# Attention steps of a two-block transformer: column sums, rotations and gates issued on TensorE after the transposes and weighted sums of their step

## The diff under test

Three pieces of code in TensorE's loop over the steps move, unchanged, behind the transposes and the weighted sum of the same step. In the piece that stays, local names are renamed so that the moved ones still see the spare slot. No other engine's program changes.

```diff
-        if s in STAT_AT1:
-            kind, n = STAT_AT1[s]
-            B.clear(*d)
-            w.wait_ge(*done("qk_square", l, kind, n))
-            w.wait_ge(*done("landed_consts"))
-            sums(e, D, m["consts"][:, C_BLOCK:C_BLOCK + P], K.w1, T1).then_inc(*did("qk_stat", l, kind, n))
-            B.emptied(d, ("qk_var", l, kind, n))
-        if s in ROT_AT1:
...
-        if s in GATE_AT1:
...
         if s in SUBSTAT:
             h = SUBSTAT.index(s)
-            D, d = (K.psum[2], (4, 5)) if h >= 2 else (D, d)
-            B.clear(*d)
+            S, b = (K.psum[2], (4, 5)) if h >= 2 else (D, d)
+            B.clear(*b)
...
         if s - 3 in UNIT_AT1[l]:
...
         if s - 4 in UNIT_AT1[l]:
...
+        if s in STAT_AT1:
+            kind, n = STAT_AT1[s]
+            B.clear(*d)
+            w.wait_ge(*done("qk_square", l, kind, n))
+            w.wait_ge(*done("landed_consts"))
+            sums(e, D, m["consts"][:, C_BLOCK:C_BLOCK + P], K.w1, T1).then_inc(*did("qk_stat", l, kind, n))
+            B.emptied(d, ("qk_var", l, kind, n))
+        if s in ROT_AT1:
...
+        if s in GATE_AT1:
...
```

More of the change, by code:

```diff
@@ L800, in tensor_attention @@
             B.emptied((3,), ("factors_out", l))
-        if s in STAT_AT1:
-            kind, n = STAT_AT1[s]
-            B.clear(*d)
-            w.wait_ge(*done("qk_square", l, kind, n))
-            w.wait_ge(*done("landed_consts"))
-            sums(e, D, m["consts"][:, C_BLOCK:C_BLOCK + P], K.w1, T1).then_inc(*did("qk_stat", l, kind, n))
-            B.emptied(d, ("qk_var", l, kind, n))
-        if s in ROT_AT1:
-            kind, n = ROT_AT1[s]
-            B.clear(*d)
-            w.wait_ge(*done("normed", l, kind, n))
-            sums(e, D, m["consts"][:, C_ROT16:C_ROT16 + P], K.raw1[kind == "q"], T1).then_inc(*did("rot", l, kind, n))
-            B.emptied(d, ("sin", l, kind, n))
-        if s in GATE_AT1:
[L815 to L820, removed]
         if s in SUBSTAT:
             h = SUBSTAT.index(s)
-            D, d = (K.psum[2], (4, 5)) if h >= 2 else (D, d)
-            B.clear(*d)
+            S, b = (K.psum[2], (4, 5)) if h >= 2 else (D, d)
+            B.clear(*b)
             w.wait_ge(*done("sub_square", l, h))
-            sums(e, D, ones, K.sub[h][0], T1).then_inc(*did("sub_stat", l, h))
-            B.emptied(d, ("sub_var", l, h))
+            sums(e, S, ones, K.sub[h][0], T1).then_inc(*did("sub_stat", l, h))
+            B.emptied(b, ("sub_var", l, h))
         if s == RECSTAT:
@@ L860, in tensor_attention @@
             B.emptied((7,), ("o", l, u))
+        if s in STAT_AT1:
[6 more added lines that the diff above has]
+        if s in ROT_AT1:
+            kind, n = ROT_AT1[s]
+            B.clear(*d)
+            w.wait_ge(*done("normed", l, kind, n))
+            sums(e, D, m["consts"][:, C_ROT16:C_ROT16 + P], K.raw1[kind == "q"], T1).then_inc(*did("rot", l, kind, n))
+            B.emptied(d, ("sin", l, kind, n))
+        if s in GATE_AT1:
+            n, g = GATE_AT1[s]
+            B.clear(*d)
+            w.wait_ge(*done("conv", l, n))
+            w.wait_ge(*done("landed_gates", l))
+            sums(e, D, K.gates[:, g, n, :], K.xc, T1).then_inc(*did("gate", l, n, g))
+            B.emptied(d, ("gate_tanh", l, n, g))
     for n in range(2, DC):
```

## What the kernel has to compute

```python
for l in range(DEPTH):
    ...
    proj = hn @ w_in[l]
    q, k, v, xr, gate = jnp.split(proj, splits, axis=-1)
    ...
    q = apply_partial_rope(rms_norm(q, q_norm_g[l]), cos, sin)   # sums of squares, rotation
    k = apply_partial_rope(rms_norm(k, k_norm_g[l]), cos, sin)
    ...
    o_attn = diff_attention(q, k, v, lam)          # (softmax_0 - lam * softmax_1) @ v, 4 heads
    o_attn = (rms_norm(o_attn, subln_g[l]) * (1.0 - lam_init)).reshape(B, T, D_ATTN)
    o_rec = rg_lru_branch(xr, gate, ...)           # conv, two block-diagonal gates, scan, gelu
    o_rec = rms_norm(o_rec, rec_norm_g[l])
    h = h + jnp.concatenate([o_attn, o_rec], axis=-1) @ w_out[l]
    ...
```

## Baseline

| what | value |
|---|---|
| time, median of 3 | 2861.69 us (2861.5 to 2862.23) |
| profiled execution, its own time | 2856.49 us |
| profiled execution, span | 2854.3 us |
| TensorE matmul (PE) busy | 2766.9 us, 97% |
| VectorE (DVE) busy | 1640.1 us, 57% |
| ScalarE (ACT) busy | 1267.7 us, 44% |
| chain that ended last, by engine | PE 85%, DVE 9%, ACT 4%, issue 2% |
| chain, L587 + L590 + L593 | 24% + 23% + 24% |
| chain, L659 | 2% |

### Its profile

How to read it: one execution, slowest core, us unless ns; L and a number is a source line. 1 busy time by engine, 2 the same in 40 slices (tenths; PEclk the granted TensorE clock), 3 DMA queues, 4 the chain that set the end, 5 groups by cost and what they waited for, 6 DMA issues and landing times.

```text
span 2854.3 us, 39048 instructions
## 1 busy us (share of the span) xinstructions
PE 2766.9 (97%) x15752; PEld 2345.3 (82%) x15752; DVE 1640.1 (57%) x2465; ACT 1267.7 (44%) x2133; POOL 403.1 (14%) x305
## 2 busy tenths in 40 slices
PE   8999999999989999999999999999999999999997
PEld 7879999999877788887668888888776688888886
DVE  6786545454777745454876466333658764753335
ACT  5574322224674422223564545333445644443333
POOL 2222000001222000001333120000313331200003
PEclk9999999999999999999999999999999999999999
DMA  4112222322112233332123223332221232233232
GB/s 145 52 45 67 89 91 90 94 89 82 53 45 74 93 96 97 98 94 92 56 75 126 86 70 96 96 96 96 85 82 64 75 126 81 67 104 96 96 97 67
DMA packets 71922, 244.35 MB, mean 86 GB/s; under 512 B 9152, under 2 KB 10816, under 8 KB 71744
## 3 DMA queue, kind: packets, MB, share of 16 engines
q1 hardware_dynamic: 66528, 235.50, 25.7%
q10 hardware_dynamic: 5216, 6.36, 0.7%
HBM read 239.73 MB, written 2.10 MB: 85 GB/s over the span
## 4 chain that ended last, share of the span: by engine, by line
PE 85%; DVE 9%; ACT 4%; issue 2%; POOL 0%; ACTq 0%; DVEq 0%
PE psum L587 24%; PE psum L593 24%; PE psum L590 23%; PE psum L659 2%; PE psum L916 1%; PE psum L1089 1%; PE psum L682 1%; PE psum L684 1%; PE psum L1101 1%; PE psum L686 1%; PE psum L944 1%; PE psum L933 1%; DVE weights_hi_lo L1766 1%; PE psum L969 1%; ACT weights_hi_lo L1190 1%
## 5 line engine op out<-in xcount | busy, mean ns | idle before, releaser
L587 PE MATMUL psum<-act_hi_lo,weights_hi_lo 128*128 128x264 f32 (+2 forms) x2544 | 776.4, 344 | 3.7 <-ACT temp L1299 2.8
L590 PE MATMUL psum<-act_hi_lo,weights_hi_lo 128*128 128x264 f32 (+2 forms) x2544 | 750.8, 334 | 1.9 <-DVE weights_hi_lo L1766 1.9
L593 PE MATMUL psum<-act_hi_lo,weights_hi_lo 128*128 128x264 f32 (+2 forms) x2544 | 752.2, 335 | 0.0
L1190 ACT ACTIVATE weights_hi_lo<-weights_float 128x1024 fp32r<-128x1024 f32 (+2 forms) x446 | 463.6, 1042 | 497.7 <-PE psum L593 430.4
L1766 DVE TENSOR_TENSOR weights_hi_lo<-weights_float,weights_hi_lo 128x1024 fp32r<-128x1024 f32 (+2 forms) x432 | 540.3, 1251 | 216.8 <-ACT weights_hi_lo L1190 215.7
L587 PE MATMUL psum<-hidden_hi_lo,weights_hi_lo 128*128 128x512 f32 (+2 forms) x1584 | 519.5, 358 | 3.7 <-DVE x_residual L2019 1.4
L593 PE MATMUL psum<-hidden_hi_lo,weights_hi_lo 128*128 128x512 f32 (+2 forms) x1584 | 511.3, 352 | 1.4 <-DVE hidden_hi_lo L2029 1.4
L590 PE MATMUL psum<-hidden_hi_lo,weights_hi_lo 128*128 128x512 f32 (+2 forms) x1584 | 510.9, 352 | 1.3 <-DVE weights_hi_lo L1766 1.3
L587 PEld LDWEIGHTS psum<-act_hi_lo,weights_hi_lo 128*128 128x128 f32 x2544 | 439.7, 189 | 68.0 <-issue 17.7
L593 PEld LDWEIGHTS psum<-act_hi_lo,weights_hi_lo 128*128 128x128 f32 x2544 | 438.4, 188 | 48.0
L590 PEld LDWEIGHTS psum<-act_hi_lo,weights_hi_lo 128*128 128x128 f32 x2544 | 438.0, 188 | 48.3 <-issue 2.6
(11 more groups left out here) (291 smaller groups left out, 3331.4 us busy)
## 6 DMA issues: line engine op xcount, KB each, us to landing
weights_float<-in_w_ff SPq DMA_DIRECT2D x128, 512.0 KB, 3.6
weights_float<-in_w_gu SPq DMA_DIRECT2D x88, 512.0 KB, 3.6
weights_float<-in_w_in SPq DMA_DIRECT2D x70, 512.0 KB, 3.6
weights_float<-in_w_down SPq DMA_DIRECT2D x32, 448.0 KB, 3.3
weights_float<-in_w_out SPq DMA_DIRECT2D x16, 512.0 KB, 3.7
weights_float<-in_w_down SPq DMA_DIRECT2D x16, 512.0 KB, 3.5
weights_float<-in_w_mv SPq DMA_DIRECT2D x16, 512.0 KB, 3.2
weights_float<-in_w_mix SPq DMA_DIRECT2D x16, 512.0 KB, 3.3
```

Of the source, the lines that this page charges most:

```text
L587: e.matmul(slot[:, place:place + c1 - c0], w_hi[:, col], x_hi[:, c0:c1], start=first, stop=False)
L590: e.matmul(slot[:, place:place + c1 - c0], w_lo[:, col], x_hi[:, c0:c1], start=False, stop=False)
L593: mm = e.matmul(slot[:, place:place + c1 - c0], w_hi[:, col], x_lo[:, c0:c1], start=False, stop=final)
L1190: e.activation(K.parts(n)[0][:, 0:cols], K.staged(n)[:, 0:cols], ACT.Copy).then_inc(*K.did("hi", n))
```

## On the chip

New time over old: 1.0022, so close to no change.

| | before | after |
|---|---|---|
| time, median of 20 | 2861.36 us (2855.94 to 2864.59) | 2866.23 us (2863.68 to 2872.57) |
| ratio, 95% interval | 1 | 1.0022 (1.0016 to 1.0028) |
| span of the profiled execution | 2854.3 us | 2864.1 us |

What follows compares the result with a forecast made beforehand. TensorE was taken to set the end of block 1's attention steps, so any matmul's wait counts. Losses summed to about +8 us, 3 to 4 returning, giving 2866 us, range 2861.5 to 2871.5.

Steps and rivals of the forecast that it cites:

- main idea: Attention steps of block 1: TensorE stands in nearly the whole chain; moved sums stop covering waits, so losses outnumber gains.
- Losses of about 8 us: Attention steps of both layers: losses sum to about +8 us; 3 to 4 return through shorter score-matmul waits for exponentials.
- Steps 33 and 49: Transposes moved ahead of their sum wait longer: +0.9 us at step 33 of layer 0, +0.9 at 49 in each layer.
- Steps 41 and 42: First gate follows a weighted sum of about 1.1 us; second gate, waiting for its tanh, slips too: about +1.0 each layer.
- Tiles after steps 27 and 55: Next tile takes the gate's bank at once, without the weighted sum or transpose between: about +1 us in each layer.
- Weighted sums of steps 25, 41 and 45: Now right behind their step's product, they may wait for their eviction: +1.5 us in all.
- The way to the other side: Weighted sums cover waits of sums at steps 25 to 30 and 54, earlier evictions help ScalarE; time ends at 2860 us.

## Looking back

### Why the prediction came out right in time, and where its steps failed

The forecast was 2866 us, slower but within 0.2%, and 2866.23 us came out, just over that bound. Half of its main idea held: a sum over partitions was the cover of a wait, and behind the transpose or weighted sum it covers nothing. The other half, that TensorE stands in nearly the whole chain of the attention steps, did not. It has 85% of the chain over the whole program, but before, in the attention of layer 1 (695 to 890 us), it has about 102 of 195 us, VectorE 53 and ScalarE 25. So a sum that starts late also costs by way of VectorE and ScalarE, which read it.

The main cause of the measured outcome is the order of six of the fourteen steps, 25, 27, 33, 38, 49 and 50. With their sums put ahead again and the eight others left last, the kernel took 2860.77 us beside 2859.23 before (ratio 1.0004, 0.9995 to 1.0014), and in the traces the attention of layer 1 went from 3.0 us longer than before to 0.5 us shorter, that of layer 0 from 6.4 longer to 0.5 longer. (These are shifts: how much later than before the score matmuls start, counted from step 21, up to step 62 of layer 1 and step 64 of layer 0.) What happens in these steps is of two kinds.

First, transposes lost their cover (steps 33, 38, 49). The chain of waits of the changed kernel at step 49 of layer 1 shows it: start, length, engine, line.

```profile
827.58 1.74 DVE arena L1990
829.33 0.21 DVE arena L1898
...
829.58 0.66 PE psum L822 x4
830.24 0.11 PE psum L825
830.35 0.89 PE psum L659 x4
```

VectorE combines the probabilities (L1990) and empties the bank that the transposes need (L1898) until 829.54. The kernel before has this row of VectorE there:

```profile
821.20 0.28 DVE L1898 COPY arena<-psum 128x128 f32<-128x128 f32 x1
```

Before, the sum of 0.89 us ran in that time, and the transposes began at 821.53, as soon as the bank was empty; now the sum comes after them. VectorE gained nothing by the new order: L1898 began 8.05 us later than before (829.25 in the timeline), just as the scores of step 48 did.

Second, sums that come behind a weighted sum are late for engines that work through a fixed program (steps 25, 27, 50). The same view at steps 25 to 27 of layer 1:

```profile
753.94 0.89 PE psum L834 x8
754.83 0.22 PE psum L838 x2
755.05 0.91 PE psum L659 x4
...
755.98 0.72 DVE temp L1914
...
756.72 0.66 ACT temp L1239
...
757.40 0.65 ACT temp L1241
...
758.06 1.28 ACT L1299
...
759.36 0.70 ACT temp L1299
760.06 0.49 ACT temp L1337
...
760.69 0.91 PE psum L834 x6
```

The weighted sum of step 25 (1.11 us) comes first, so the sum, VectorE's reading of it (L1914), ScalarE's root (L1239, L1241), the tanh of a gate (a table load and L1299) and at last the copy (L1337) all come later, and the weighted sum of step 27 waits 0.39 us for that copy. The transpose of step 26 had been moved ahead of the gate, but ScalarE still took the gate first. With ScalarE's copy moved ahead of the tanh that wait was gone, and the loss from step 25 to 28 fell from 0.7 us to 0.1 us. The Trainium skill, on the page "Perfetto Trace Analysis", section "Optimization Strategy", says to look for the gaps of the engine that one optimizes for and find out which semaphore, set by which instruction, ends each. The traces agree in part: five places make up the 3.0 us of layer 1, but the idle times listed in front of TensorE's instructions grew by 1.7 us only.

At step 50 the loss runs through VectorE. Starts of the rotations of steps 50 and 54 in layer 1, first before, then after:

```profile
824.32 1.05 PE L659 MATMUL psum<-temp,consts 128*128 128x264 f32 x4
835.37 1.16 PE L659 MATMUL psum<-temp,consts 128*128 128x264 f32 x4 [0.90 <-DVE temp L1969]
```

```profile
834.38 1.06 PE L659 MATMUL psum<-temp,consts 128*128 128x264 f32 x4
845.41 1.16 PE L659 MATMUL psum<-temp,consts 128*128 128x264 f32 x4 [0.43 <-DVE temp L1969]
```

Between the two, the chain that ended last runs mostly through VectorE, and it takes as long in both kernels, 11.05 and 11.03 us. The first rotation starts 1.1 us late, behind the weighted sum of its step, so the second does too; only 0.4 us, the weighted sum of step 54 that now runs in the wait, come back.

Point by point:

- Losses of about 8 us, of which 3 to 4 return because the score matmuls behind them already wait for exponentials: the return failed, and the agreement in time is partly luck. The score matmuls' waits for exponentials in layer 1 were 4.9 us before and 4.9 us after, because VectorE and ScalarE became late together with TensorE, and the shift of layer 1 never shrank. In layer 0 only 0.3 us returned (a shift of 4.4 us at the scores of step 46 and of 4.1 at those of step 48). The traces show 6.4 + 3.0 us in the two layers, near the sum before its return, though the terms came out otherwise; 1.6 us or so of it is a low clock (below). That the medians differ by 4.9 us only, as forecast, is not shown to come from any return.
- Steps 33 and 49, where the transpose loses its cover, 0.9 us each: step 49 cost 0.9 us in layer 1 and 1.4 in layer 0, where VectorE came 0.5 us later than TensorE's shift. Step 33 cost 0.3 us in waits, and behind it the clock fell; in the run with sums last only behind transposes, where the clock did not fall there, it cost 0.55 us.
- Steps 41 and 42, 1 us in each layer for a tanh later by a weighted sum: failed, it cost 0 us. The second gate came 3.55 us after the first instead of 4.67, so its wait had not been set by the first gate's start. ScalarE was busy with other work: before, the first gate's sum ended at 146.4 us, and ScalarE began the table load for its tanh at 147.96.
- Tiles after steps 27 and 55, which take the gate's bank at once, about 1 us in each layer: step 28 cost 0.3 us in each layer, the wait for the tanh being partly covered by the scores of that step. Step 55, left reordered with the six steps put back, cost nothing that stayed.
- Weighted sums of steps 25, 41 and 45 waiting for their own copies, 1.5 us in all: the 0.7 us from step 25 to 27 was there, by another way, a later sum passed on by VectorE and ScalarE. Steps 41 and 45 lost nothing that stayed.
- Not foreseen: step 38 (0.4 us), and the rotation of step 50, behind a weighted sum, through which the squares for step 53 and the rotation of step 54 came late (0.6 us in layer 1).
- The way to the other side, weighted sums that cover waits of sums, was real but small: with the six steps put back, the weighted sum of step 54 covers part of the rotation's wait, 0.90 us before and 0.46 then, and layer 1 is 0.5 us shorter.

That sums of squares alone carry the loss, as was expected after the result, was also a wrong theory: with only these last layer 1 grew by 1.1 us, with only rotations and gates last by 1.5 us, with both by 3.0 us.

### What to carry to other kernels

On an engine that is always busy, short independent work is worth most in front of the instruction whose operand comes just in time; look for waits shorter than that work, or for starts that fit the operand's arrival to 0.1 us, before moving it away. A reordering on one engine can gain nothing while the engine that consumes both results keeps the old order, as at steps 26 and 27, so look at both programs. Decide by step, not by kind: here eight of fourteen steps could be reordered with no loss clear of the noise, and one of them gained 0.5 us in layer 1.

### What the runs showed of the hardware

TensorE's granted clock fell behind a wait in some executions and not in others. Behind step 33 of layer 0, the changed kernel's windows (stretch, its length, busy time of PE, PEld, DVE, ACT and POOL with instructions, granted clock, DMA share, GB/s) read:

```profile
122.00:124.00 2.00, 0.41 (x2) 0.38 (x3) 1.81 (x4) 0.17 (x1) 1.50 (x2) 1.00 0.00 0
124.00:126.00 2.00, 2.00 (x10) 1.81 (x9) 1.57 (x3) 1.32 (x5) 0.00 (x0) 0.64 0.00 0
126.00:128.00 2.00, 2.00 (x10) 1.76 (x9) 0.90 (x1) 1.96 (x3) 0.00 (x0) 0.51 0.15 23
128.00:130.00 2.00, 2.00 (x12) 1.21 (x12) 0.72 (x2) 1.83 (x2) 0.00 (x0) 1.00 0.72 246
```

TensorE was busy for 0.41 us of two, and then the granted clock fell to about half, 1.2 GHz, for some 3.5 us: the quarter tile behind it took 3.09 us (124.50 to 127.59), where the next quarter tiles take 1.5. That loses (1 - 0.64) x 2 + (1 - 0.51) x 2 = 1.7 us. The Trainium skill, on the page "TensorE: Matmul & The Clock Gate", section "What's actually happening", describes a gate with just these two states that goes by how busy the engine has been; the trace agrees in level, and its order of events fits. The clock fell in this place in three of the four profiled kernels that have the sum behind the transpose (idle times of 1.79, 1.79 and 1.80 us) and in none of the four that have it ahead (0.90 to 1.37 us). But the longest idle time goes with no drop: with sums last only behind transposes TensorE was idle for 2.07 us there, and the clock stayed high:

```profile
120.00:122.00 2.00, 0.03 (x1) 0.00 (x0) 1.81 (x3) 0.24 (x1) 2.00 (x2) 1.00 0.00 0
122.00:124.00 2.00, 1.90 (x12) 1.74 (x13) 1.74 (x4) 0.99 (x4) 0.02 (x1) 1.00 0.00 0
```

And with only rotations and gates last, the clock fell at steps 21 to 23, where nothing had been changed:

```profile
86.00:88.00 2.00, 2.00 (x11) 2.00 (x11) 1.97 (x4) 1.99 (x4) 0.00 (x0) 0.50 0.00 0
```

So the idle time alone does not decide it, the drops also come and go between executions, and one profile of each kernel cannot say how often the reordering causes one. The kernel before had two drops in the first block as well, behind the steps compared here (at 222 to 228 and 872 to 876 us, the granted clock down to 0.50 and 0.57), and the changed kernel two (at 124 to 128 and 882 to 886 us), so low clock does not explain the 9.8 us between their spans. The time goes with the mean granted clock: before, on one chip, the median was 2859.03 us over the 18 runs at 0.995 and 2862.64 us over the 10 at 0.994. The changed kernel's 14 runs at 0.995, from another comparison, have a median of 2866.27 us, 7.2 us above those 18. Why the profiled spans differ by 9.8 us and the medians by 4.9 us is settled only so far as that before's profiled run was one of its fastest.
